# A second DMA queue for the weights of a hybrid residual block: odd units issued by ScalarE

## The chip, the cores and the metric

One Trainium2 chip, eight cores. Every core runs the same program on its own 64 of the 512 tokens and reads all the weights for itself; no core waits for another. The metric is device time in microseconds of the slowest core. Engines are named as in the profile: PE is TensorE (PEld its weight loads), DVE is VectorE, ACT is ScalarE, POOL is GpSimd, SP is SyncE.

## The reference

One layer, in float32, for 512 tokens of width 2048:

```python
h = rmsnorm(x, mix_pre_g);  proj = h @ w_in                  # 2048 x 7168
a = conv31(glu(a_in));  y_a = silu(layernorm(a)) @ w_a_out   # 1024 x 2048
y_b = (pooling_mixer(b_in) * pool_scale) @ w_b_out           # 1024 x 2048
merged = sigmoid(g_a) * y_a + sigmoid(g_b) * y_b
x = x + rmsnorm(merged @ w_o, mix_post_g)                    # 2048 x 2048
up = conv3(rmsnorm(x, ffn_pre_g) @ w_up)                     # 2048 x 11264
x = x + rmsnorm((gelu(u_gate) * u_val) @ w_down, ffn_post_g) # 5632 x 2048
e = (p @ w_ple) * sigmoid(x @ w_ple_gate)                    # 256 x 2048, 2048 x 2048
return x + rmsnorm(e, ple_post_g)
```

## The kernel before

The weights are cut into 121 units, the list `UNITS`, in the order of use: `w_in` (units 0 to 19), `pool_w` (20), `w_b_out` (21 to 24), `w_in` again (25 to 32), `w_a_out` (33 to 36), `w_o` (37 to 44), then `w_up` and `w_down` interleaved (45 to 110: four units of `w_up`, and from the third group on two of `w_down`), `w_ple` (111), `w_ple_gate` (112 to 119) and the rest of `w_ple` (120). A whole unit is 128 partitions of 16 KB, 2 MB. `raw` holds five units (`RAW_SLOTS`); unit u lies in slot u % 5.

A unit is worked on in two halves. ACT copies a half to float32r in `hi` (`split_step` in its program, L807), DVE subtracts that from the half and writes the rest in place (`low`, L1121), and PE multiplies with both (L477, L479, L647). `hi` has five half slots (`HI_SLOTS`). The list `SPLIT` names the halves that are split; `pool_w`, `w_b_out` and `w_ple` are used unsplit (`PLAIN`). ACT and DVE do the rest of the layer's work between halves, at places written out by hand: tap products (L895), rows out of PSUM (L1005), the last tap of the small convolution (L1019), GELU and the like.

Order around the change: SP's program is one loop over `UNITS` (L393, L400, L403). Ahead of unit u it waits until PE has used both halves of unit u-5 (`halves_used`, which PE raises by one after each half, in order), and then issues the load, whose landing raises `raw_in` of the slot by 16. ACT's split of half number q waits for PE to have used half q-5 of `SPLIT`, for its `hi` slot; the first half of a unit waits for `raw_in` as well. PE waits for `hi_ready` and `lo_ready`. Besides, ACT issues the load of `columns` at the start (L841) and half of the output at the end (L1110); POOL issues four small loads (L411 to L420).

Of the kernel before, what the change touches and what calls it, by code (L numbers as in the profile page):

```python
# [56 lines left out]
UNIT = 8 * W  # L57
# [3 lines left out]
RAW_SLOTS = 5  # L61
# [5 lines left out]
UNITS = []  # L67
# [22 lines left out]
U_PLE = len(UNITS)  # L90
# [9 lines left out]
SPLIT = [(u, h) for u, unit in enumerate(UNITS) for h in range(2) if unit[0] not in PLAIN and (u, h) != (U_GATE, 0)]  # L100
# [7 lines left out]
def steps_of(u, h):  # L108

    return [(0, HALF // 2), (HALF // 2, HALF)] if (u, h) in TWO_STEPS else [(0, HALF)]  # L110
# [3 lines left out]
PLE_LATE = 2 * PLE_BLOCK  # L114
PIECES = {u: [(0, HALF), (HALF, UNIT)] for u in range(U_GATE + 1, LAST + 1)}
PIECES[U_PLE_END] = [(PLE_LATE, 3 * PLE_BLOCK), (3 * PLE_BLOCK, 7 * PLE_BLOCK // 2), (7 * PLE_BLOCK // 2, UNIT)]
STEPS_TO = dict(zip(SPLIT, np.cumsum([0] + [len(steps_of(*half)) for half in SPLIT]).tolist()))


def split_count(u, h, i):  # L120

    return STEPS_TO[u, h] + i + 1

# [79 lines left out]
def build(nc, x_rows, columns, consts, p_t, w, gains, out):  # L203
    ctx = ExitStack()
    with ctx:  # L205
# [10 lines left out]
        def place(name, shape, offset, dt=F32):  # L216
            return nc.alloc_sbuf_tensor_at(name, shape, dt, offset=offset)
# [6 lines left out]
        raw = place("raw", [P, RAW_SLOTS, UNIT], r_raw)  # L224
# [98 lines left out]
        def pe_out(i):  # L323

            rows, _, a, b = E_PARTS[i]
            return ps[rows, (5, 6, 7, 5)[i], 0:b - a]
# [11 lines left out]
        raw_in = [sem(f"raw_in{s}") for s in range(RAW_SLOTS)]  # L338
# [5 lines left out]
        halves_used, turned, ln_summed, gain_made = (sem(n) for n in ("halves_used", "turned", "ln_summed", "gain_made"))  # L344
# [25 lines left out]
        def used(u, h=1):  # L370

            return 2 * u + h + 1
# [9 lines left out]
        @body.sync  # L382
        def _(sp):
            for i in range(2):
                part = slice(i * D // 2, (i + 1) * D // 2)
                sp.dma_start(resid[0:ROWS, part], x_rows[:, part]).then_inc(x_in[i], 16)
            for u, (name, *at) in enumerate(UNITS):

                if u >= RAW_SLOTS:
                    sp.wait_ge(halves_used, used(u - RAW_SLOTS))  # L390
                s, src = u % RAW_SLOTS, w[name]
                if name == "pool_w":
                    sp.dma_start(raw[:, s, 0:HALF], src).then_inc(raw_in[s], 16)  # L393
                    continue
                for i in at:
                    src = src[i]
                if u in PIECES:
                    for i, part in enumerate(PIECES[u]):
                        part = slice(*part)
                        sp.dma_start(raw[:, s, part], src[:, part]).then_inc(piece_in[u][i], 16)  # L400
                    continue
                part = slice(0, PLE_LATE if u == U_PLE else UNIT)
                sp.dma_start(raw[:, s, part], src[:, part]).then_inc(raw_in[s], 16)  # L403
            for pair in range(PAIRS):
                sp.wait_ge(y_ready, pair + 1)
                sp.dma_start(block(out, 2 * pair), x_pair(pair)[LOWER]).then_inc(out_done, 16)
            sp.wait_ge(out_done, 16 * NG)
# [385 lines left out]
        def _(act):  # L793
            f = nc.scalar.activation

            def split_step(u, h, i):

                q, (a, b) = SPLIT_NO[u, h], steps_of(u, h)[i]
                if q >= HI_SLOTS and i == 0:

                    before = q - HI_SLOTS
                    act.wait_ge(halves_used, used(*SPLIT[before]))
                if u in PIECES:
                    act.wait_ge(piece_in[u][h], 16)
                elif (u, h - 1) not in SPLIT_NO:
                    act.wait_ge(raw_in[u % RAW_SLOTS], 16 * (u // RAW_SLOTS + 1))
                f(hi[:, q % HI_SLOTS, a:b], raw[:, u % RAW_SLOTS, h * HALF + a:h * HALF + b], ACT.Copy).then_inc(hi_ready, 1)  # L807

            def split(u, h):
                for i in range(len(steps_of(u, h))):  # L810
                    split_step(u, h, i)

# [31 lines left out]
            for n in range(NG):  # L844
                act.wait_ge(xg_ready, n + 1)
                part = slice(Q * n, Q * n + Q)
                f(xg_hi[:, part], xg[:, part], ACT.Copy).then_inc(xg_hi_ready, 1)
            split(0, 0)
            split(0, 1)
            act.wait_ge(x_in[0], 16)  # L850
            act.wait_ge(x_in[1], 16)
            f(x_squares[:], resid[0:ROWS], ACT.Square, accum_out=total[:, R_X:R_X + 1]).then_inc(total_ready, 1)
            split(1, 0)
            row_std(R_X, ROWS)
            split(1, 1)
# [63 lines left out]
            for u in range(U_GATE_A, U_OUT_A):  # L919
                for h in range(2):  # L920
                    split(u, h)
                    at = (u - U_GATE_A, h)
# [105 lines left out]
            def f_high(j):  # L1028
# [4 lines left out]
                f(f_st[:, j % (LAG + 1), :, 0], ff[:], ACT.Copy).then_inc(f_hi_ready, 1)  # L1033

            gate_end = {g + 1: j for j, (g, _) in enumerate(U_UP)}
            val_end = {v + 1: j for j, (_, v) in enumerate(U_UP)}
            for u in range(U_UP[0][0] + 2, U_PLE):
                for h in range(2):
# [74 lines left out]
        def _(dve):  # L1113
# [242 lines left out]
            def f_low(j):  # L1356
                dve.wait_ge(f_hi_ready, j + 1)
                dve.tensor_tensor(f_st[:, j % (LAG + 1), :, 1], ff[:], as_f32(f_st[:, j % (LAG + 1), :, 0]), ALU.subtract).then_inc(f_lo_ready, 1)

            gate_end = {g + 1: j for j, (g, _) in enumerate(U_UP)}  # L1360
            val_end = {v + 1: j for j, (_, v) in enumerate(U_UP)}
            for u in range(U_UP[0][1] + 1, U_PLE):
                for h in range(2):
# [143 lines left out]
```

## Time and profile before

| | |
|---|---|
| median of 3 runs | 764.08 us (762.74 to 785.81) |
| the profiled execution | 763.16 us |
| its span, core 3, the slowest of 8 | 761.4 us |
| spans of the eight cores | 756.2 to 761.4 us |
| PE, DVE, ACT busy | 688.3, 631.6, 566.2 us |
| weights on SP's queue | 251.67 MB, 96.6% of 16 engines' span |

The span runs from the first to the last instruction of one core; the execution's own time is 1.8 us longer. Busy times of engines overlap, so they do not add up to the span. Unless a row says otherwise, it is of core 3.

### The profile page before, as it was taken

To read this page: it belongs to the slowest core of one execution; us is meant where nothing else is said; L and a number is where in the kernel's file an instruction comes from. 1 tells how busy PE (TensorE), PEld (TensorE's weight loads), DVE (VectorE), ACT (ScalarE), POOL (GpSimd) and SP (SyncE) were. 2 spreads that over 40 slices of the span, in tenths; PEclk is the share of its full clock that TensorE was granted. 3 is DMA by queue.
4 is the path that set the end of the run, shared out by engine and by line. 5 is a ranking of instruction groups with operands and counts; after the bars stand their busy time and mean duration, and the time that the engine had idled before them with its cause. 6 is when DMAs were issued, how large, how long until landed. Compare 5 with 4: busy or idle time off the path is not lost. (4 is left out here: it accounts for less than half of the span.)

```text
span 761.4 us, 7574 instructions; the slowest of 8 cores (756.2 to 761.4 us)
## 1 busy us (share of the span) xinstructions
PE 688.3 (90%) x2826; PEld 416.7 (55%) x2826; DVE 631.6 (83%) x670; ACT 566.2 (74%) x649; POOL 18.9 (2%) x27
## 2 busy tenths in 40 slices
PE   1999999999999998999999999898989797978796
PEld 1665654534545554555666565565555454554464
DVE  2777889689879988888897979879797978887887
ACT  2867999775888777977786776867676777776885
POOL 0000000000000000400000000000000000000011
PEclk9999999999999999888888888999999999999899
DMA  8999999999999999999999999999999999999992
GB/s 257 341 336 345 339 344 339 344 343 345 337 340 343 343 344 343 342 346 333 325 334 343 337 346 343 341 343 343 344 339 343 343 347 345 343 343 337 341 339 76
DMA packets 19620, 253.13 MB, mean 332 GB/s; under 512 B 2264, under 2 KB 2264, under 8 KB 3328
## 3 DMA queue, kind: packets, MB, share of 16 engines
q1 hardware_dynamic: 19104, 251.67, 96.6%
q10 hardware_dynamic: 304, 0.60, 0.3%
q8 instruction: 22, 0.36, 0.2%
q0 software_dynamic: 176, 0.38, 0.2%
q14 instruction: 14, 0.11, 0.0%
HBM read 252.12 MB, written 0.52 MB: 332 GB/s over the span
## 5 line engine op out<-in xcount | busy, mean ns | idle before, releaser
L1121 DVE TENSOR_TENSOR low<-raw,hi 128x2048 fp32r<-128x2048 f32 (+1 forms) x230 | 512.9, 2258 | 97.3 <-ACT hi L807 96.1
L807 ACT ACTIVATE hi<-raw 128x2048 fp32r<-128x2048 f32 (+1 forms) x230 | 425.7, 1885 | 75.7 <-DMA raw<-w_up 30.5
L477 PE MATMUL ps<-hi,x_hi 128*66 128x512 f32 x348 | 145.5, 418 | 0.1
L479 PE MATMUL ps<-hi,x_lo 128*66 128x512 f32 x348 | 144.7, 416 | 0.0
L477 PE MATMUL ps<-low,x_hi 128*66 128x512 f32 x348 | 100.3, 413 | 2.6 <-DVE low L1121 2.5
L477 PE MATMUL ps<-hi,xg_hi 128*66 128x512 f32 (+1 forms) x224 | 90.3, 403 | 4.7 <-ACT hi L807 4.4
L479 PE MATMUL ps<-hi,xg_lo 128*66 128x512 f32 (+1 forms) x224 | 89.1, 398 | 0.0
L647 PE MATMUL ps<-low,f_st 128*128 128x512 f32 x176 | 55.1, 439 | 25.7 <-DVE low L1121 25.4
L477 PEld LDWEIGHTS ps<-low,x_hi 128*66 128x66 f32 x348 | 49.8, 145 | 40.0 <-DVE low L1121 6.6
L477 PEld LDWEIGHTS ps<-hi,x_hi 128*66 128x66 f32 x348 | 51.3, 147 | 35.1 <-issue 1.8
L479 PEld LDWEIGHTS ps<-hi,x_lo 128*66 128x66 f32 x348 | 51.2, 147 | 34.2 <-issue 1.4
L477 PE MATMUL ps<-low,xg_hi 128*66 128x512 f32 (+1 forms) x224 | 62.8, 402 | 6.5 <-DVE low L1121 5.6
L647 PEld LDWEIGHTS ps<-low,f_st 128*128 128x128 f32 x176 | 33.4, 204 | 43.8 <-DVE low L1121 38.3
L647 PE MATMUL ps<-hi,f_st 128*128 128x512 f32 x176 | 52.6, 423 | 2.5 <-ACT hi L807 2.2
L477 PEld LDWEIGHTS ps<-low,xg_hi 128*66 128x66 f32 (+1 forms) x224 | 31.2, 148 | 33.3 <-DVE low L1121 18.9
L477 PEld LDWEIGHTS ps<-hi,xg_hi 128*66 128x66 f32 (+1 forms) x224 | 33.3, 149 | 26.3 <-ACT hi L807 7.8
L479 PEld LDWEIGHTS ps<-hi,xg_lo 128*66 128x66 f32 (+1 forms) x224 | 33.4, 149 | 17.9 <-issue 0.3
L895 ACT ACTIVATE product<-a_t,par 128x66 f32<-128x66 f32 x152 | 39.6, 338 | 4.2 <-DVE conv L1169 3.8
L647 PEld LDWEIGHTS ps<-hi,f_st 128*128 128x128 f32 x176 | 34.5, 203 | 12.7 <-ACT hi L807 5.0
L1005 ACT ACTIVATE stage<-ps,rstd 66x512 f32<-66x512 f32 x22 | 14.9, 676 | 30.1 <-PE ps L477 30.1
L495 PE MATMUL ps<-raw,mixed 128*66 128x512 f32 x64 | 27.7, 593 | 1.1 <-issue 1.1
L477 PE MATMUL ps<-hi,m_hi 128*66 128x512 f32 x64 | 25.4, 397 | 0.0
(167 smaller groups left out, 520.4 us busy)
## 6 DMA issues: line engine op xcount, KB each, us to landing
raw<-w_up SPq DMA_DIRECT2D x44, 2048.0 KB, 18.7
raw<-w_in SPq DMA_DIRECT2D x28, 2048.0 KB, 22.2
raw<-w_down SPq DMA_DIRECT2D x22, 2048.0 KB, 20.2
raw<-w_o SPq DMA_DIRECT2D x8, 2048.0 KB, 18.2
raw<-w_ple_gate SPq DMA_DIRECT2D x14, 1024.0 KB, 17.7
raw<-w_b_out SPq DMA_DIRECT2D x4, 2048.0 KB, 18.6
raw<-w_a_out SPq DMA_DIRECT2D x4, 2048.0 KB, 18.4
raw<-w_ple_gate SPq DMA_DIRECT2D x1, 2048.0 KB, 18.2
```

The costliest lines, as they stand in the source:

```text
L477: mm = pe.matmul(o, x_hi[:, first + k, 0:rows], cols, start=is_hi and first + k == 0, stop=not is_hi and first + k == chunks - 1)
L479: pe.matmul(o, x_lo[:, first + k, 0:rows], cols, start=False, stop=False)
L495: mm = pe.matmul(ps[0:NEAR, bank], x_st[:, k, EXT - NEAR:], raw[:, u % RAW_SLOTS, k * W:(k + 1) * W], start=k == 0, stop=k == HC - 1)
L647: mm = pe.matmul(ps[:, banks[b]], x_st(k), part[:, i * W:(i + 1) * W], start=is_hi and k == 0, stop=not is_hi and k == chunks - 1)
L807: f(hi[:, q % HI_SLOTS, a:b], raw[:, u % RAW_SLOTS, h * HALF + a:h * HALF + b], ACT.Copy).then_inc(hi_ready, 1)
L895: f(product[:, n % PRODUCTS, q], a_t[:, c, k:k + NEAR], ACT.Identity, scale=param(C_CAW + k * HC + c)).then_inc(product_ready, 1)
L1005: f(stage[0:NEAR, 2 * (j % 2) + side], ps[0:NEAR, up_bank(j, side)], ACT.Identity, scale=rstd[0:NEAR, R_X2:R_X2 + 1]).then_inc(up_ready, 1)
L1121: dve.tensor_tensor(low[:, u % RAW_SLOTS, part], raw[:, u % RAW_SLOTS, part], as_f32(hi[:, q % HI_SLOTS, a:b]), ALU.subtract).then_inc(lo_ ...
```

## The change

Units with an odd number from 5 to 109, but for those whose unit two before is not split (23 and 25), are put into a list `ACT_LOADS`: 51 units. SP's loop passes over them. ACT issues them, on the DMA queue of its own: the load of unit u stands in its program ahead of the split of half (u-2, 1), with the same wait for the slot that SP had. Sizes, sources, slots and landing semaphores stay as they were.

```diff
+ACT_LOADS = [u for u in range(RAW_SLOTS, U_PLE) if u % 2 and UNITS[u][0] != "pool_w" and (u - 2, 0) in SPLIT]
...
             for u, (name, *at) in enumerate(UNITS):
+                if u in ACT_LOADS:
+                    continue
 
                 if u >= RAW_SLOTS:
                     sp.wait_ge(halves_used, used(u - RAW_SLOTS))
...
+            def load_unit(u):
+
+                act.wait_ge(halves_used, used(u - RAW_SLOTS))
+                name, *at = UNITS[u]
+                src = w[name]
+                for i in at:
+                    src = src[i]
+                act.dma_start(raw[:, u % RAW_SLOTS], src[:, 0:UNIT]).then_inc(raw_in[u % RAW_SLOTS], 16)
+
             def split(u, h):
+                if h == 1 and u + 2 in ACT_LOADS:
+                    load_unit(u + 2)
                 for i in range(len(steps_of(u, h))):
                     split_step(u, h, i)
```

## Rows read from the trace of the kernel before

**Rows 1.** The page: slices of the span (DMA busy tenths, GB/s) and SP's queue.
```profile
DMA  8999999999999999999999999999999999999992
GB/s 257 341 336 345 339 344 339 344 343 345 337 340 343 343 344 343 342 346 333 325 334 343 337 346 343 341 343 343 344 339 343 343 347 345 343 343 337 341 339 76
q1 hardware_dynamic: 19104, 251.67, 96.6%
```
**Rows 2.** Table of stretches, core 3; the heading row names the columns.
```profile
core 3: us, PE busy (x) PEld busy (x) DVE busy (x) ACT busy (x) POOL busy (x), PEclk, DMA share, GB/s
345.00:390.00 45.00, 43.53 (x175) 27.69 (x173) 38.60 (x51) 34.49 (x37) 0.00 (x0) 0.81 0.98 330
480.00:690.00 210.00, 186.40 (x773) 114.16 (x771) 176.46 (x174) 152.20 (x138) 0.31 (x1) 0.97 1.00 343
```
**Rows 3.** Timeline of ACT: start, duration, instruction [idle before, releaser].
```profile
571.50 3.72 ACT L807 ACTIVATE hi<-raw 128x2048 fp32r<-128x2048 f32 x2 [2.03 <-DMA raw<-w_up]
577.66 3.72 ACT L807 ACTIVATE hi<-raw 128x2048 fp32r<-128x2048 f32 x2 [2.44 <-DMA raw<-w_up]
584.25 1.92 ACT L807 ACTIVATE hi<-raw 128x2048 fp32r<-128x2048 f32 x1 [2.31 <-DMA raw<-w_up]
...
590.39 3.70 ACT L807 ACTIVATE hi<-raw 128x2048 fp32r<-128x2048 f32 x2
...
596.15 1.92 ACT L807 ACTIVATE hi<-raw 128x2048 fp32r<-128x2048 f32 x1 [1.49 <-DMA raw<-w_down]
```
**Rows 4.** SP's load line L403, 480 to 690 us: issue ns, issue to landing.
```profile
L403 SPq DMA_DIRECT2D raw<-w_up x19: 327/328/328, 480.1 to 634.4; - x19
...
DMA to landing us min/median/max: 17.0/21.1/23.6
```
**Rows 5.** The chain of waits that ended last: start, duration, what.
```profile
671.50 22.69 DMA raw<-w_down
694.23 0.04 issue
694.28 1.92 ACT hi L807
...
723.27 15.41 DMA raw<-w_ple_gate
738.72 0.04 issue
738.76 1.92 ACT hi L807
```
**Rows 6.** ACT's output line L1110: issue ns (min, median, max), issue to landing.
```profile
L1110 ACTq DMA_DIRECT2D out<-resid x2: 572/618/665, 757.3 to 758.0; - x2
...
DMA to landing us min/median/max: 2.9/2.9/3.0
```
**Rows 7.** The page: busy time, share of the span, instructions.
```profile
PE 688.3 (90%) x2826; PEld 416.7 (55%) x2826; DVE 631.6 (83%) x670; ACT 566.2 (74%) x649; POOL 18.9 (2%) x27
```
**Rows 8.** SP's load line L403, core 3, 345 to 390 us.
```profile
DMA to landing us min/median/max: 11.0/11.5/13.1
```
**Rows 9.** Table of stretches, core 5.
```profile
345.00:390.00 45.00, 43.53 (x175) 27.75 (x174) 38.62 (x51) 34.51 (x36) 0.00 (x0) 0.81 0.99 323
```
**Rows 10.** SP's load line L403, core 5, 345 to 390 us.
```profile
DMA to landing us min/median/max: 10.0/10.6/13.5
```
**Rows 11.** Table of stretches, core 0.
```profile
345.00:390.00 45.00, 42.40 (x190) 26.25 (x189) 40.50 (x44) 35.74 (x35) 0.00 (x0) 1.00 1.00 344
```
**Rows 12.** SP's load line L403, core 0, 345 to 390 us.
```profile
DMA to landing us min/median/max: 17.4/19.6/22.1
```
**Rows 13.** SP's load line L403, core 3, 140 to 300 us.
```profile
DMA to landing us min/median/max: 16.7/18.6/21.7
```
**Rows 14.** Issues by line, 225 to 226 us: size, median us to landing.
```profile
raw<-w_o SPq DMA_DIRECT2D x1, 2048.0 KB, 18.1
gains_in<-gains POOLq DMA_DIRECT2D x2, 24.0 KB, 7.7
```

## The prediction

> **What bounds the kernel now.** I read the page's slices and queue table first. The 16 DMA engines are busy in nine tenths or more of every slice but the first and the last, at 325 to 347 GB/s, and queue q1, which SyncE alone feeds with weights, holds 251.67 MB and 96.6% of the engines' time [rows 1]. By the table of stretches the DMA share is 1.00 from 480 to 690 us at 343 GB/s, while PE is busy 186 of 210 us and ACT 152 [rows 2]. So the time is the weights' bytes over the rate that one queue gets, plus a short head and tail.
>
> Next the timeline of ACT, where a first half's split starts when its unit has landed: ACT picks up units at 571.50, 577.66, 584.25, 590.39 and 596.15 us [rows 3], which is 24.65 us over four, a unit every 6.16 us. ACT idles before most of them, waiting for the DMA.
>
> Then how far ahead the loads are issued. From 480 to 690 us SyncE issues a unit 21.1 us (median) before it lands [rows 4]: 3.4 units are queued. Every unit waits in one line, so the ring never runs dry and units land in the order in which they are used. The chain of waits closes on this line: two of its last pieces are loads of 22.69 and 15.41 us, after PE freed a slot [rows 5]. A microsecond in which the DMA engines stand idle before the last weight has landed is therefore a microsecond of the time, unless a faster stretch gives it back.
>
> **The change part by part.** 51 of the odd units from 5 to 109 leave SyncE (23 and 25 stay, since the unit two before them is not split). It adds no bytes and no computation.
>
> *ACT's added wait.* It is for the slot of unit u-5. The half that ACT splits next, (u-2, 1), already waits for the hi slot of half (u-4, 0), which PE finishes later, and PE takes the units in order. So the wait adds nothing; unit 27, behind the unsplit units, is the one exception. Cost 0.
>
> *ACT's added issues.* SyncE's issue takes 328 ns [rows 4]; ACT's two in this trace (outputs) took 572 and 665 [rows 6]. 51 times 0.33 to 0.67 is 17 to 34 us of ACT. ACT is busy 566 of 761 us [rows 7] and idles about 2 us before most units [rows 3], which covers it: cost 0. In a stretch where that cover is gone, each pair of units would take up to 0.67 us more on ACT. SyncE saves the same issues, but it only waited anyway: gain 0. Nothing is moved past POOL's queue.
>
> *The lead of the odd loads.* This is the step that costs. ACT can issue the load of u only when its program reaches the second half of u-2, so after the first half of u-2 has been sent to the engine, which needs u-2 to have landed. In the undisturbed stretch that is unit 91 at 577.66 us for unit 93, which ACT wants at 590.39 [rows 3]: a lead of 12.7 us if the sequencer runs past the split, 12.7 - 1.9 = 10.8 if the issue waits for it to end. It had 21. Two transfers of 6.16 us fit in 12.3, so there is no room left behind an odd unit: ACT's ring is empty from one odd landing to the next issue, and SyncE's ring must fill that gap with an even unit, whose slot hangs on PE.
>
> Bounds of the price. Below: 0, if an even unit always fills the gap. Above: if the engines share their time half and half, an odd unit takes 12.3 us, plus about 2.9 us that even 128 KB needed from issue to landing [rows 6], against 10.8 us of lead: 4.4 us late, 51 times, 224 us. A better row: in one stretch of this trace some cores already run at such a lead. From 345 to 390 us, core 3 has 11.5 us (median) and moves 330 GB/s, core 5 has 10.6 us and 323 GB/s, both with TensorE's granted clock at 0.81, between its levels of 1.2 and 2.4 GHz; core 0, with 19.6 us at the full clock, moves 344 [rows 2, 8 to 12]. Against 343 that is 3.8% and 5.8%, mean 4.8%. PE's pace on those cores is part of it (43.5 of 45 us busy), so 4.8% on all loads is near a ceiling: 4.8% of 51 pairs x 12.3 us = 628 us is 30 us. I take half, since half of the loads get the short lead: 15 us.
>
> *The stretch with the slower clock.* On core 3 the lead falls from 18.6 us (median, 140 to 300 us) to 11.5 (345 to 390) and is back at 21.1 later [rows 4, 8, 13]. The kernel spent 7 us of queued loads there without losing them at the end. The odd loads no longer have them to spend: 0 to 7 us, and I take half, 3.5.
>
> **The sum.** 763.16 us (the profiled execution; its span is 761.4 us, and the median of the runs is 764.08, 0.9 above) + 0 + 0 + 15 + 3.5 = 782 us. The tail behind the last weight is untouched.
>
> On the same step the Trainium skill, "DMA: Bandwidth & Descriptors", section "Issuing engines are not separate DMA queues", says that DMAs started from several engines run on the same 16 DMA engines and interleave, and that issuing from more of them saves only the sequencer's issue time. By that rule alone the sum would end at 763 us. The trace agrees that issue time is no bound (0.33 us in each 6.16).
>
> **Rivals.**
>
> *A, nothing is lost (761 to 772 us).* For it: transfers may be taken up by whichever ring has work, and in the ideal schedule they are. With an odd unit landing at 0, its successor issued by 2 us and the next even unit some 9 us after 0, one ring or the other has work all the time, and a pair still takes 12.3 us. It decides if the even slots come free regularly. Against it: landings are irregular (5.8 to 6.6 us apart in [rows 3]), and a load that waits for the one before it has no line behind it to even that out.
>
> *B, faster: two rings get more out of the DMA engines.* Place: units 5 to 109; it decides if the rate rises above what one queue reaches anywhere. The best slice shows 347 GB/s against 343 [rows 1, 2]. At 347 throughout, 628 us shrink by 628 x 4/347 = 7 us: 756. For 2% (15.3 us) the rate would have to be 343/(1 - 15.3/628) = 352, above every slice. Against it: a share of 1.00 leaves no idle engine to fill.
>
> *C, much slower: half-and-half sharing with SyncE's ring always full.* A second queue is served beside the first, not behind it: POOL's two loads of 24 KB, issued at 225 us, landed after 7.7 us, the weights issued by SyncE then after 18.1 [rows 14]. Even units then land early and stand in their slots while the odd one comes at half rate. At 1 us late in each of 51 pairs beyond the sum it is 833, and at the 4.4 us above 763 + 224 = 987. Against it: SyncE has at most two even units to issue before it must wait for an odd one's slot, so its ring runs empty and the odd one gets the full rate. The skill's same page, section "Queues, rings and completion order", says that a DMA engine goes round its queues packet by packet. By that rule the half share is what an odd load gets whenever an even one is queued.
>
> *D, the change does not do what it says.* Excluded by the code but for two units: nothing else gates the list, and the slots of ACT's units hold the same semaphores.
>
> **Chances.** The forecast 0.50 (773 to 801), A 0.30, B 0.10, C 0.10. The range goes from A's lower end, 761, to the forecast with its ceilings, 763 + 30 + 7 = 800, put at 801; B's gains and C lie outside. 2% is 15.3 us, about what a measurement of this kernel can tell from no change: under 749 or over 779. Slower: C and 0.42 of the forecast, 0.52. Same: A, 0.08 of the forecast and 0.04 of B, 0.42. Faster: the rest of B, 0.06.
>
> **What would show it.** ACT's own queue must carry 51 units, 107 MB, and q1 some 145. Right: the issue-to-landing median of ACT's loads is 10 to 13 us; SyncE's is longer for some units than the need of ACT; the DMA share in 480 to 690 us drops to 0.95 to 0.98 and the rate to 330 to 337 GB/s; ACT's waits for raw grow and sit before odd units. The added issues show as ACT's own DMA rows of 0.3 to 0.7 us with no work late behind them. A share of 1.00 at 343 GB/s would make A right; over 347, B. The prediction is wrong in its main step if ACT's loads land after 10 to 13 us and the rate does not fall.

## The result

The changed kernel takes 828.0 us (median of 6 runs, 823.62 to 833.58), the kernel before 764.46 in the same session: a ratio of 1.085 (95% interval 1.082 to 1.088). The forecast was 782 with a range of 761 to 801: the sign was right and the size far off. A second measurement on another chip gave 1.075 (1.070 to 1.081). In the session of e1 to e4 below, every run of the kernel before was in the slower state (one die at a granted clock of 0.87, its slowest core at 773.0 us in the median, the other die at 0.95 and 759.8 us), so the ratios of these four have no interval and are also given die by die, as the median of each die's slowest core, first on the die with the lower clock.

### The profile page after: what moved, and what is told of

The parts are those of the page before. It is cut to its first block, busy times and chain, and to the rows that moved or that the text cites. A ratio compares the mean times of both kernels' runs of the same rounds, so it can differ in the third digit from the quotient of the medians.

```text
span 821.8 us, 7574 instructions; the slowest of 8 cores (805.1 to 821.8 us)
## 1 busy us (share of the span) xinstructions
PE 696.4 (85%) x2826; PEld 418.1 (51%) x2826; DVE 631.5 (77%) x670; ACT 565.4 (69%) x649; POOL 18.8 (2%) x27
## 3 DMA queue, kind: packets, MB, share of 16 engines
q1 hardware_dynamic: 11760, 144.71, 52.7%
q10 hardware_dynamic: 7648, 107.56, 37.9%
## 4 chain that ended last, share of the span: by engine, by line
DMA 65%; PE 16%; ACT 8%; DVE 7%; issue 3%; SPq 0%; ACTq 0%; DVEq 0%
DMA raw<-w_up 30%; DMA raw<-w_down 17%; DMA raw<-w_in 11%; PE ps L481 5%; ACT hi L811 5%; DMA raw<-w_o 4%; DVE low L1136 4%; PE ps L651 3%; PE ps L499 3%; DMA raw<-w_b_out 2%; PE ps L483 2%; DMA raw<-w_a_out 1%; ACT product L910 1%; PE ps L730 1%; DVE conv L1195 1%
## 5 line engine op out<-in xcount | busy, mean ns | idle before, releaser
L481 PE MATMUL ps<-hi,xg_hi 128*66 128x512 f32 (+1 forms) x224 | 91.2, 407 | 11.2 <-ACT hi L811 11.1
L651 PEld LDWEIGHTS ps<-hi,f_st 128*128 128x128 f32 x176 | 33.4, 197 | 19.3 <-issue 12.2
## 6 DMA issues: line engine op xcount, KB each, us to landing
raw<-w_up SPq DMA_DIRECT2D x22, 2048.0 KB, 12.7
raw<-w_in SPq DMA_DIRECT2D x17, 2048.0 KB, 13.4
raw<-w_in ACTq DMA_DIRECT2D x11, 2048.0 KB, 12.1
```

The lines of the kernel that those rows point to most:

```text
L481: mm = pe.matmul(o, x_hi[:, first + k, 0:rows], cols, start=is_hi and first + k == 0, stop=not is_hi and first + k == chunks - 1)
L651: mm = pe.matmul(ps[:, banks[b]], x_st(k), part[:, i * W:(i + 1) * W], start=is_hi and k == 0, stop=not is_hi and k == chunks - 1)
```

## The profile after

The profiled execution took 823.62 us, its span is 821.8 us on core 1. The page of the changed kernel, to be held against [rows 1] and [rows 7]; in the queue lines stand packets, MB, share of 16 engines' span:

```profile
PE 696.4 (85%) x2826; PEld 418.1 (51%) x2826; DVE 631.5 (77%) x670; ACT 565.4 (69%) x649; POOL 18.8 (2%) x27
...
DMA  8999998989899996899999898889898989799991
GB/s 260 340 344 346 317 347 284 333 309 329 289 329 309 323 335 241 327 310 339 340 333 334 300 342 276 298 291 323 301 318 317 332 270 337 258 337 319 306 332 48
...
q1 hardware_dynamic: 11760, 144.71, 52.7%
q10 hardware_dynamic: 7648, 107.56, 37.9%
...
DMA 65%; PE 16%; ACT 8%; DVE 7%; issue 3%; SPq 0%; ACTq 0%; DVEq 0%
```

In the kernel before, q10 held only `columns` and the output, which are in its line above as well:

```profile
q10 hardware_dynamic: 304, 0.60, 0.3%
```

The change did what it says: ACT's queue q10 now carries 107 MB of weights. The engines' busy time on the two queues barely rose: 96.6% + 0.3% of 761.4 us was 737.8 us, and 52.7% + 37.9% of 821.8 us is 744.6. What grew is the rest of the span, from 23.6 to 77.2 us: the DMA engines now stand idle for some 54 us that they used before, spread over the whole stretch (the eights and lower digits). No slice is above 347 GB/s, and the work of DVE and ACT is what it was.

Where the idle time comes from is seen in ACT's timeline. The first number is the start, the second the duration, in brackets the idle time before and what ended it:

```profile
571.43 1.91 ACT L811 ACTIVATE hi<-raw 128x2048 fp32r<-128x2048 f32 x1 [5.65 <-DMA raw<-w_up]
571.46 0.33 ACTq L820 DMA_DIRECT2D raw<-w_up  x1
573.25 5.51 ACT L811 ACTIVATE hi<-raw 128x2048 fp32r<-128x2048 f32 x3
581.53 1.92 ACT L811 ACTIVATE hi<-raw 128x2048 fp32r<-128x2048 f32 x1 [2.77 <-DMA raw<-w_up]
581.55 0.34 ACTq L820 DMA_DIRECT2D raw<-w_down  x1
```

At 571.43 us ACT, after 5.65 us of idleness, gets an odd unit and starts its first half; 0.03 us later its sequencer issues the next odd load, while the split still runs, and the second half follows at 573.25, 1.82 us after the first, as in the kernel before. So the issue itself costs ACT nothing here. But the three halves behind it go through without a stop: the even unit had landed already. Then ACT stands until the next odd unit. Two units are worked off in one go, and the third is awaited.

The chain of waits between 595 and 675 us closes on these loads alone (start, duration, what; the steps of 0.02 to 0.04 us between them are left out):

```profile
595.65 15.38 DMA raw<-w_up
...
611.15 10.73 DMA raw<-w_up
...
621.98 13.44 DMA raw<-w_down
...
635.53 15.46 DMA raw<-w_up
...
651.10 9.96 DMA raw<-w_up
...
661.16 13.06 DMA raw<-w_down
...
674.33 17.98 DMA raw<-w_up
```

Each of these odd loads is issued 0.10 to 0.12 us after the landing of the one before it. The loop issue, landing, issue sets the pace here: six turns from 595.65 to 674.33 us are 13.1 us each, where a pair of units took 12.3 us before ([rows 3], two times 6.16). By the page's part on the chain, DMA now holds 65% of the span, loads of w_up alone 30% of it.

SyncE's issues in the same stretch show why some turns are long (x2 is two issues, the second 0.33 us before the end of the row: 603.36 and 643.22 us):

```profile
592.34 11.35 SPq L407 DMA_DIRECT2D raw<-w_up  x2
621.25 0.33 SPq L407 DMA_DIRECT2D raw<-w_down  x1
632.58 10.97 SPq L407 DMA_DIRECT2D raw<-w_up  x2
661.65 0.33 SPq L407 DMA_DIRECT2D raw<-w_down  x1
673.00 0.33 SPq L407 DMA_DIRECT2D raw<-w_up  x1
```

Held by nothing but a free slot, SyncE issues an even unit before ACT issues the odd unit that is used ahead of it; of the seven odd loads above only the one at 661.16 us comes first. Four odd loads were issued 0.7 to 3.3 us behind an even one and took 13.4 to 18.0 us; the two issued 7.8 and 7.9 us behind one took 10.7 and 10.0. The queue lines for the odd load of 595.65 us, from 596 to 600 us and then from 600 to 603 (a packet counts whole where it starts, so a share can pass 100%):

```profile
q1 hardware_dynamic: 79, 1.29, 104.9%
q10 hardware_dynamic: 1, 0.02, 1.0%
```
```profile
q10 hardware_dynamic: 35, 0.57, 59.3%
q1 hardware_dynamic: 23, 0.29, 36.0%
```

For some 4 us next to nothing of the odd load moves, then the two loads share the engines, and from 603 to 607 us the odd one has them nearly alone (101.4%).

## The experiments

Ratios are against the kernel before on the same chip and in the same session (774.83 us for e1 to e4, 770.27 for e5 to e8, 772.11 for e9 to e11); an interval is of 95%; times from issue to landing are medians. Four theories stood: L, the short lead alone; S, two rings share the engines, so that even units come early and odd ones late; R, two queues lower the rate; P, PE and its clock.

**e1: the load one place earlier.**

```diff
-                if h == 1 and u + 2 in ACT_LOADS:
+                if h == 0 and u + 2 in ACT_LOADS:
```

> The load of an odd unit u stands ahead of the first half of u-2 in ACT's program, not of its second half; the wait there is the same as the one that this half's split has anyway. The issue then comes when ACT has sent off unit u-3, some 4 us earlier: a lead of about 16 us where the changed kernel has 12.4 (median). Theory L (an odd load is issued only after the odd one before it has landed, and a lead of two units is too short): 765 to 785 us, the DMA share back over 0.97. Theory S (the two rings share the engines half and half, so that even units land before they are needed and odd ones late): much the same, 765 to 790, as 16 us hold a transfer at half rate. Theory R (two queues lower the rate of the DMA engines): stays above 810. Theory P (PE, idle and with a lower granted clock, is what became slower): some gain with less PE idleness, no figure.

Measured: 809.5 us (802.67 to 812.2), 1.045 (die by die 1.040 and 1.054). A good part is back, with 15.4 us from issue to landing, but not nearly all: L and S as sized there both missed, and R's 810 was touched from below.

**e2: one queue, the odd units held back.**

```diff
                 if u in ACT_LOADS:
-                    continue
+                    sp.wait_ge(hi_ready, split_count(u - 2, 0, 0))
...
-                if h == 1 and u + 2 in ACT_LOADS:
-                    load_unit(u + 2)
```

> SyncE issues every unit again, in order and on one queue, but for each of the same 51 odd units it first waits until ACT has finished the first half of u-2. The lead of the odd units is then as short as in the changed kernel or shorter by about 1.9 us, and the even unit behind each has to wait for it. Theory L: as slow as the changed kernel, 815 to 850 us. Theory S: the queue delivers in the order of use and no unit has its rate halved, so little is lost: 764 to 785 us. Theory R: 764 to 770, one queue.

Measured: 791.5 us (789.01 to 793.25), 1.022 (die by die 1.022 and 1.032). With the odd loads issued even later than ACT does it, the loss is 16.7 us, 24.6 on the die with the higher clock, where the change lost 57 to 64. L alone cannot be the cause. S's 785 was too good as well.

**e3: ACT issues the even units as well.**

```diff
-ACT_LOADS = [u for u in range(RAW_SLOTS, U_PLE) if u % 2 and UNITS[u][0] != "pool_w" and (u - 2, 0) in SPLIT]
+ACT_LOADS = [u for u in range(RAW_SLOTS, U_PLE) if UNITS[u][0] != "pool_w" and (u - 2, 0) in SPLIT]
```

> ACT issues the even units from 6 to 110 too, at the same place two units ahead; SyncE keeps those that it has around the unsplit units and from 111 on. One queue again, every load with the short lead, and twice the issues on ACT. Theory L: at least as slow as the changed kernel, 825 to 870 us. Theory S: close to the kernel before, 764 to 790. Theory R: 764 to 775. If ACT's issues themselves cost, some 0.33 us for each of 103 loads, 34 us at most, come on top of either.

Measured: 800.4 us (798.91 to 801.73), 1.033 (die by die 1.032 and 1.047). This is far under L's 825, and above S's 790 and R's 775, in reach of these only if ACT's issues cost something on top. Twice the issues on ACT and the short lead for all loads still cost far less than alternating between two queues. The table of stretches of e3 (length, busy us of PE, PEld, DVE, ACT, POOL, then PE's granted clock, DMA share, GB/s) shows where a short lead costs in one queue:

```profile
140.00:300.00 160.00, 149.10 (x558) 77.06 (x557) 120.37 (x168) 104.75 (x155) 1.54 (x3) 0.90 0.87 292
480.00:690.00 210.00, 190.52 (x769) 118.29 (x768) 175.60 (x169) 151.60 (x139) 0.00 (x0) 0.89 1.00 344
```

From 480 to 690 us nothing is lost at all: 344 GB/s at a share of 1.00, with a median of 11.7 us from issue to landing for w_up there. Most of the loss sits from 140 to 300 us, where the share is 0.87 (1.00 before). ACT has the mixer's other work between its halves there, and stands 12.1 us for DVE's `conv` and 10.9 us for PE ahead of `sig_a` (3.8 and 7.4 before), with loads still to be issued behind; that this makes the loads late is read from the program's order, not tested.

**e4: less work for PE.** It leaves out the products of the weights' high part with the activations' low part.

```diff
-                        if is_hi:
-                            pe.matmul(o, x_lo[:, first + k, 0:rows], cols, start=False, stop=False)
```

> The changed kernel without the products of the weights' high part with the low part of the activations (a third of the matmuls of w_in, w_a_out, w_o and w_up); loads, splits and waits as they are. Theories L, S and R: PE is not what bounds, and the time stays within 2% of the changed kernel, 812 to 835 us. Theory P: PE's work and its lower clock are on the path, and the time falls under 800 us.

Measured: 819.0 us (818.09 to 820.22), 1.057 (die by die 1.056 and 1.074). PE's busy time fell to 587 us. Against the changed kernel's 1.075 to 1.085, measured on other chips, that is a gain of 2 to 3% by the first figure, but of 1% or less by the die with the higher clock: at most a small part, not the cause. P as stated (under 800) falls.

**e5: the changed kernel beside the next three.** No edit.

> The changed kernel itself, for the comparisons with the three runs beside it. All theories: 1.07 to 1.10 times the kernel before on the same chip (1.085 measured). Over 1.05 it stands clear of e1 (1.045); under that, the chips differ and the earlier ratios can't be set beside each other.

Measured: 827.6 us, 1.075 (1.070 to 1.081).

**e6 and e7: the same gates on two queues and on one.** Both hold every unit from 6 to 110 back until ACT is two units before it. In e6 ACT issues the odd ones, in e7 SyncE issues all.

```diff
 e6, in SyncE's loop, ACT's loads as in the changed kernel:
                 if u in ACT_LOADS:
                     continue
+                if (u in ACT_LOADS or u % 2 == 0) and RAW_SLOTS <= u < U_PLE and name != "pool_w" and (u - 2, 0) in SPLIT:
+                    sp.wait_ge(hi_ready, split_count(u - 2, 0, 0))
 e7, the same gate, and without these:
-                if u in ACT_LOADS:
-                    continue
...
-                if h == 1 and u + 2 in ACT_LOADS:
-                    load_unit(u + 2)
```

> The changed kernel, but SyncE holds each even unit u from 6 to 110 back as well, until ACT has finished the first half of u-2. Both queues then load two units ahead. Theory L (the short lead alone): like e3, where one queue carried every load with a lead of 12 us, 1.03 times before. Theory S (two rings halve each other's rate): an odd and an even unit are in flight all the time, each takes up to 12.3 us and about 1 to 2 us from issue to first packet, against a lead of 10.4 to 12.3: slower than the changed kernel, 1.09 to 1.20. Theory R (a lower rate with two queues): as slow as the changed kernel, 1.08.

> The same holding back of every unit, odd and even, until ACT has finished the first half of u-2, but SyncE issues all of them on its one queue. It differs from the run before it only in the queue of the odd units (and in 1.9 us more delay for these). Theory L: the same time as the two queues with the same gates. Theories S and R: far faster than these, 1.02 to 1.05 times before, as e3.

Measured: e6 830.5 us, 1.079 (1.076 to 1.082); e7 792.2 us, 1.030 (1.026 to 1.034). The queue of the odd units, and nothing else but 1.9 us less delay in e6's favour, is worth 38.3 us. e7 lay where S and R had it; e6's ratio lay a little under S's 1.09 to 1.20, in reach of R's. Issue to landing from 480 to 690 us, of e6's loads by SyncE, of e6's by ACT, then of e7's:

```profile
DMA to landing us min/median/max: 8.5/11.2/13.6
```
```profile
DMA to landing us min/median/max: 10.5/11.3/14.0
```
```profile
DMA to landing us min/median/max: 9.0/10.4/12.0
```

and the stretch from 480 to 690 us, e6 and then e7:

```profile
480.00:690.00 210.00, 180.60 (x731) 106.23 (x729) 160.38 (x162) 138.44 (x129) 0.00 (x0) 0.94 0.89 318
```
```profile
480.00:690.00 210.00, 189.38 (x764) 115.37 (x763) 169.23 (x161) 147.13 (x132) 0.00 (x0) 0.90 0.99 331
```

Both kernels load equally far ahead. On two queues the engines have nothing to do for 11% of the stretch, on one for 1%. In e6 it is the even unit that is late: in this stretch ACT stands 44.0 us for SyncE's loads and 6.4 for its own. SyncE's load issued at 605.88 us is an example; ACT's was issued at 609.84, in the order of use, and ACT got the even unit at 617.19. The queue lines from 613 to 617 us:

```profile
q10 hardware_dynamic: 79, 1.29, 75.6%
q1 hardware_dynamic: 40, 0.39, 23.7%
```

While the last 0.39 MB of the even unit came in, 1.29 MB of the odd unit went past it, and the even load after it waits for ACT's split of this one. An estimate from these rows: issue to landing plus the split, 11.2 + 1.9 us in e6 and 10.4 + 1.9 in e7, are 13.1 and 12.3 us per pair, for 51 pairs 41 us; measured were 38.3.

**e8: two queues that keep the order.** SyncE loads the first 8 KB per partition of every unit, ACT the second, and `raw_in` rises by 32 per unit (the unsplit units are loaded by SyncE in two pieces). `ACT_LOADS` has the even units too, SyncE's loop no longer passes over them, and ACT issues at the place of e1; these lines are left out below.

```diff
-                act.dma_start(raw[:, u % RAW_SLOTS], src[:, 0:UNIT]).then_inc(raw_in[u % RAW_SLOTS], 16)
+                act.dma_start(raw[:, u % RAW_SLOTS, HALF:UNIT], src[:, HALF:UNIT]).then_inc(raw_in[u % RAW_SLOTS], 16)
...
+                end = PLE_LATE if u == U_PLE else UNIT
+                for at in (0,) if u in ACT_LOADS else (0, end // 2):
+                    part = slice(at, at + end // 2)
+                    sp.dma_start(raw[:, s, part], src[:, part]).then_inc(raw_in[s], 16)
```

> Two queues, about as many bytes on ACT's as in the changed kernel, but both queues keep the order of use: of every unit from 5 to 110 beside the unsplit ones and those behind them SyncE loads the first 8 KB of each partition and ACT the second 8 KB, issued ahead of the first half of u-2 as in e1. Theory S: since a unit's two halves travel together, sharing takes nothing away; 1.00 to 1.025. Theory L: the lead of ACT's loads is that of e1, so 1.03 to 1.05. Theory R: 1.07 or more, two queues as before.

Measured: 783.4 us, 1.018 (1.015 to 1.021), in S's bounds and outside L's and R's. The page's queue lines: ACT's queue carries nearly as much as in the changed kernel, and the engines are busy.

```profile
q1 hardware_dynamic: 20976, 146.81, 55.5%
q10 hardware_dynamic: 14704, 105.47, 39.7%
```

So it is not the second queue as such. ACT issues at the place of e1, and e1, with whole units alternating, lost 4 to 5%. Loads and packets of half the size are a second difference from e1, and SyncE's halves are not held back; what these are worth by themselves was not tested.

**e9: whole units alternate, three ahead.**

```diff
-... (u - 2, 0) in SPLIT]
+... (u - 3, 0) in SPLIT]
...
-                if h == 1 and u + 2 in ACT_LOADS:
-                    load_unit(u + 2)
+                if h == 1 and u + 3 in ACT_LOADS:
+                    load_unit(u + 3)
```

> The changed kernel with the odd loads three units ahead: the load of u stands ahead of the second half of u-3 (units 23, 25 and 27 stay with SyncE). Its wait for the slot is then half a unit later than the wait that this half's split has anyway. The odd loads should have a lead of 18 to 20 us, near that of the kernel before. Whole units still alternate between two queues. If the loss needs both the short lead and the order that two rings break, it is nearly gone: 1.00 to 1.025 times before. If alternating whole units costs at any lead, 1.03 to 1.05, as e1 with 16 us (1.045).

Measured: 778.5 us, 1.008 (1.005 to 1.010), the first of the two forecasts. The issues by line of e9 (size, median us from issue to landing) and its stretch from 480 to 690 us, to be held against [rows 2, 4]:

```profile
raw<-w_up ACTq DMA_DIRECT2D x22, 2048.0 KB, 18.8
raw<-w_up SPq DMA_DIRECT2D x22, 2048.0 KB, 19.3
```
```profile
480.00:690.00 210.00, 185.76 (x765) 110.63 (x764) 172.41 (x175) 148.37 (x139) 0.00 (x0) 0.96 1.00 338
```

With as long a lead as before, alternating queues cost next to nothing. What makes the sharing dear is a short lead, not the number of queues.

**e10: the kernel before, with e4's cut.** The same products are left out.

> The kernel before without the products of the weights' high part with the low part of the activations, as in e4: the control for it. If the kernel before is bound by the weights' transfers, 0.985 to 1.005 times before; the gain of e4 over the changed kernel (1.057 against 1.075 to 1.085) is then PE's share of what the change lost. If it gains 2% here as well, less work on PE is worth that much in either kernel and says nothing on the change.

Measured: 772.3 us, 1.000 (0.998 to 1.002). The kernel before does not gain from less work on PE. Whatever e4 gained, from next to nothing to 3%, would thus be PE's part in what the change lost; whether by slots that come free sooner or by the granted clock was not told apart.

**e11: e8 with ACT three ahead.** Its edit is e9's on e8.

> e8 (each unit's first 8 KB per partition from SyncE, its second from ACT, so both queues keep the order of use) with ACT's loads three units ahead, ahead of the second half of u-3. Order and lead are then both near those of the kernel before. If these two are the whole of the loss: 0.995 to 1.01 times before, and ahead of e8 (1.018). If a second queue costs something of its own, it stays at 1.015 or more.

Measured: 780.0 us, 1.011 (1.007 to 1.016): on the edge of the forecast of 1.01, and under e8's 1.018, though the intervals touch and the chips differ. What the last per cent is, was not settled. No kernel tried beats the one before.

In sum, L alone falls with e2 and e7, R with e8 and e9, and P with e4 and e10. S's direction holds, by e6 against e7 above all, but its sizes missed in e1, e2, e3 and e6.

The runs side by side (median us from issue to landing of w_up; where both queues load it, SyncE's / ACT's):

| kernel | queues for the units | issue to landing | ratio |
|---|---|---|---|
| before | one | 18.7 | 1 |
| e9 | two, whole units | 19.3 / 18.8 | 1.008 |
| e11 | two, halves in order | 16.4 / 18.5 | 1.011 |
| e1 | two, whole units | 15.3 / 15.4 | 1.045 (1.040, 1.054) |
| e8 | two, halves in order | 13.3 / 12.8 | 1.018 |
| e2 | one, odd held back | 13.1 | 1.022 (1.022, 1.032) |
| e3 | one, ACT's | 11.8 | 1.033 (1.032, 1.047) |
| e7 | one, all held back | 10.4 | 1.030 |
| changed | two, whole units | 12.7 / 12.0 | 1.085, 1.075 |
| e6 | two, all held back | 11.6 / 11.2 | 1.079 |

## Why the prediction missed

*The bound* was read rightly: idle DMA engines cost their full time. Some 54 us more of idle engines and 7 us more of busy ones make up the 60 us by which the span grew.

*ACT's added wait and issues* cost nothing in the stretch shown, as said. The issue took 0.33 us under a running split, and the sequencer runs past the split, so the lead is the longer of the two that were offered.

*The lead of the odd loads* is the step that failed. Its premise held: ACT's loads land a median of 12.8 us after their issue, where 10 to 13 were forecast. Its price came from stretches of the trace with such a lead [rows 8 to 10], and these have one queue. For one queue the price was fair: the forecast took 15 us, 30 as a ceiling, and e2 lost 16.7 us (24.6 on the die with the higher clock), e7 21.9. But one queue delivers in the order of use however late it is fed, and two do not. e6 less e7 is 38.3 us, for the queue alone, and the whole change lost 57 to 64 us where the sum had 18.5. This term stood in rival C, and was set aside there with the argument that SyncE's ring runs empty and the odd load then gets the full rate. It does run empty, and the odd load does get the engines alone (from 603 to 607 us above). But by then the unit that is needed is late, ACT waits for it, and the next load waits for ACT: what the other queue took is given back too late. Nor was it the steady half share that C assumed: an even load issued first kept the engines for some 4 us, and they were shared after that. C at 1 us late per pair, 833 us, is close to the 828 measured; but that 1 us was assumed and not worked out, so the closeness is luck. The mechanism deserved more than its chance of 0.10, and the range left it out.

*Rival A*, the ideal schedule in which one ring always has work, has the same flaw: it assumed regular landings. In the table of stretches of the changed kernel from 480 to 690 us

```profile
480.00:690.00 210.00, 171.54 (x695) 104.45 (x693) 158.33 (x162) 134.32 (x122) 0.00 (x0) 0.89 0.91 307
```

the share is 0.91 at 307 GB/s (0.90 to 0.93 and 307 to 321 on the eight cores), against 0.95 to 0.98 and 330 to 337 forecast. ACT's loads there took this long from issue to landing, where one queue with every unit held back (e7) kept to 9.0 to 12.0:

```profile
DMA to landing us min/median/max: 8.8/13.4/21.0
```

*Rival B* is out: no slice of the page is above the 347 GB/s that the kernel before reaches. *The stretch with the slower clock* was not tested by itself; its 3.5 us cannot be told from the rest. PE, which the sum left out, has a small part at most, by e4 and e10.

Of the two rules of the Trainium skill that were weighed ("DMA: Bandwidth & Descriptors"), that of "Issuing engines are not separate DMA queues" gave 763 us by itself. The runs agree that a second issuing engine brings nothing (e9 and e11 are no faster than before), and the measurement decides on the rest, 828. By the Trainium skill's section "Queues, rings and completion order" of the same page, a DMA engine goes round its queues packet by packet. The trace agrees from 600 to 603 us, where packets of both queues start (23 and 35), and not from 596 to 600, where 79 of 80 are SyncE's.

## What to carry to other kernels

Where one queue keeps the DMA engines busy all the time, its line is worth something: here it delivered in the order of use. Splitting whole tiles over two queues let a tile that is needed later take a part of the rate from the one needed next, and here a longer lead hid that (0.8% lost at 19 us from issue to landing, 4 to 5% at 15, 8% at 12). Price a two-queue change by a row with two queues, or bound it by the shared rate; and before an issue is put into a computing engine's program, look whether it then waits for the landing of its own predecessor.

## What the runs showed of the hardware

ACT's sequencer issues a load while the ACTIVATE ahead of it still runs: 0.03 us after that one's start, 0.33 us long, with the next ACTIVATE not delayed. A single queue with only 11.7 us from issue to landing, for units that take 6.16 us each, kept the engines at a share of 1.00 and 344 GB/s over 210 us (e3), so the long line of the kernel before is not needed for the rate as such. And PE's granted clock from 480 to 690 us was 0.97 before (core 3) and 0.89 after (core 1), while PE's busy time fell from 186 to 172 us; but e3 shows 0.89 with PE busy 190.5 us on another chip, so these rows do not tie the lower clock to less work on PE.
